# New orders at fourteen places of a hybrid retention and attention layer, and raw token tiles split by VectorE instead of GpSimd

**Profiler page.** How to read it: one execution, slowest core, us unless ns; L and a number is a source line. 1 busy time by engine, 2 the same in 40 slices (tenths; PEclk the granted TensorE clock), 3 DMA queues, 4 the chain that set the end, 5 groups by cost and what they waited for, 6 DMA issues and landing times.

```text
span 449.1 us, 5398 instructions; the slowest of 8 cores (445.9 to 449.1 us)
## 1 busy us (share of the span) xinstructions
PE 422.3 (94%) x2094; PEld 337.3 (75%) x2094; DVE 301.5 (67%) x299; ACT 282.6 (63%) x391; POOL 166.1 (37%) x109
## 2 busy tenths in 40 slices
PE   1899999999999999999988999899999999999896
PEld 1457777688779888887867986787888888878664
DVE  1336636699854599299765544488766655998985
ACT  4278995647852863451899846789735650977750
POOL 2000004164794459154057600459657790000000
PEclk9989999999999999999999999999999999999999
DMA  7999852085764105504664375584474786999921
GB/s 197 333 304 326 306 197 107 0 278 192 234 242 157 54 0 188 187 1 142 246 223 146 140 269 182 199 250 151 145 254 163 246 292 201 315 334 347 350 92 48
DMA packets 18192, 90.22 MB, mean 201 GB/s; under 512 B 2411, under 2 KB 3947, under 8 KB 9206
## 3 DMA queue, kind: packets, MB, share of 16 engines
q1 hardware_dynamic: 17856, 89.76, 58.7%
q10 hardware_dynamic: 310, 0.11, 0.1%
HBM read 87.24 MB, written 2.62 MB: 200 GB/s over the span
## 4 chain that ended last, share of the span: by engine, by line
PE 66%; DVE 15%; ACT 10%; issue 4%; DMA 3%; SPq 0%; DVEq 0%; ACTq 0%
PE ps L1709 48%; PE ps L2061 12%; DVE w_lo L1222 5%; PE ps L1721 4%; ACT w_hi L783 4%; DMA w_raw<-stream_dram 3%; ACT soft L1072 1%; PE ps L1764 1%; DVE p_lo L1603 1%; DVE w_lo L1228 1%; DVE own_raw L1290 1%; DVE xs L1292 1%; DVE opT_raw L1582 1%; DVE opT_raw L1573 1%; ACT soft L1096 1%
## 5 line engine op out<-in xcount | busy, mean ns | idle before, releaser
L1222 DVE TENSOR_TENSOR w_lo<-w_raw,w_hi 128x2048 fp32r<-128x2048 f32 x43 | 108.2, 2538 | 6.6 <-ACT w_hi L783 6.6
L783 ACT CAST w_hi<-w_raw 128x2048 fp32r<-128x2048 f32 x56 | 105.8, 1910 | 10.0 <-PE ps L1709 7.4
L690 POOL TENSOR_TENSOR w_lo<-w_raw,w_hi 128x2048 fp32r<-128x2048 f32 x13 | 62.0, 4767 | 118.6 <-ACT w_hi L783 118.6
L1709 PE MATMUL ps<-w_hi,own_hi 128*128 128x512 f32 x120 | 48.7, 406 | 2.9 <-DVE w_lo L1222 1.3
L1709 PE MATMUL ps<-w_hi,own_lo 128*128 128x512 f32 x120 | 46.9, 391 | 0.0
L1709 PE MATMUL ps<-w_lo,own_hi 128*128 128x512 f32 x120 | 46.8, 390 | 0.0
L766 POOL TENSOR_TENSOR hn_lo<-hn_raw,hn_hi 128x512 fp32r<-128x512 f32 x20 | 34.0, 1719 | 23.9 <-ACT hn_hi L1137 23.9
L1709 PE MATMUL ps<-w_hi,hx_hi 128*128 128x512 f32 x80 | 33.3, 417 | 2.4 <-DVE hx_lo L1306 2.4
L1709 PE MATMUL ps<-qp_hi,hx_hi 128*128 128x512 f32 (+1 forms) x88 | 32.6, 371 | 0.0
L1709 PE MATMUL ps<-qp_lo,hx_hi 128*128 128x512 f32 (+1 forms) x88 | 32.5, 370 | 0.0
L1709 PE MATMUL ps<-qp_hi,hx_lo 128*128 128x512 f32 (+1 forms) x88 | 32.5, 370 | 0.0
(11 more groups left out here) (256 smaller groups left out, 992.4 us busy)
## 6 DMA issues: line engine op xcount, KB each, us to landing
w_raw<-stream_dram SPq DMA_DIRECT2D x62, 1024.0 KB, 6.6
ada<-ada_dram SPq DMA_DIRECT2D x8, 1024.0 KB, 18.2
xh<-tokens_dram SPq DMA_DIRECT2D x10, 512.0 KB, 11.5
hn_raw<-tokens_dram SPq DMA_DIRECT2D x16, 256.0 KB, 3.1
c_rows<-xh SPq DMA_DIRECT2D x2, 512.0 KB, 3.3
cT_rows<-xh SPq DMA_DIRECT2D x2, 512.0 KB, 3.6
xs<-cT_rows SPq DMA_DIRECT2D x2, 512.0 KB, 3.9
hn_raw<-c_rows SPq DMA_DIRECT2D x4, 256.0 KB, 6.0
```

Of the source, the lines that this page charges most:

```text
L690: pool.tensor_tensor(w[SLOT[n]][1][:], w_raw(n), w_high(n).bitcast(F32), ALU.subtract).then_inc(w_lo_pool, 1)
L783: act.copy(w_high(n), w_raw(n)).then_inc(w_hi, 1)
L1222: dve.tensor_tensor(w[SLOT[n]][1][:], w_raw(n), w_high(n).bitcast(F32), ALU.subtract).then_inc(w_lo_dve, 1)
L1709: ins = pe.matmul(out, stat[a], mov[b], start=start and k == 0 and i == 0, stop=stop and k == len(terms) - 1 and i == 2)
```

**Starting point.**

| | before |
|---|---|
| median of 3 runs | 452.39 us |
| profiled execution | 450.9 us, its span 449.1 us |
| TensorE busy | 422.3 us (94%) |
| VectorE busy | 301.5 us (67%) |
| ScalarE busy | 282.6 us (63%) |
| GpSimd busy | 166.1 us (37%) |
| DMA, mean | 201 GB/s |

**Reference program.**

```python
def trunk_layer(x, ctx, c, c_ctx, norm_w, w_ada, b_ada, w_in, ret_log2_decay,
                q_norm_w, k_norm_w, w_o_ret, w_o_att, w_out, update_ctx):
    shift, scale, gate = adaln_params(c, w_ada, b_ada)
    shift_c, scale_c, gate_c = adaln_params(c_ctx, w_ada, b_ada)
    hx = rms_norm(x, norm_w) * (1 + scale[:, None]) + shift[:, None]
    hc = rms_norm(ctx, norm_w) * (1 + scale_c) + shift_c
    px = hx @ w_in
    ret_k, ret_v, att_k, att_v, ret_q, ret_g, att_q, att_g, mg_ret, mg_att = split_cols(px, IN_SPLITS)
    ...
    y_ret = retention_branch(ret_q, kx, vx, ret_g, log_gamma, ctx_states)   # rms_norm per head, * silu(ret_g)
    y_att = gqa_block_attention(qxa, k_all, v_all) * jax.nn.silu(att_g)
    out = merge_branches(y_ret, y_att, mg_ret, mg_att, w_o_ret, w_o_att, w_out)
    return x + gate[:, None] * out
```

**Change tried.** Several instructions stand at another place in their engine's list. In the units, VectorE makes the low part of the raw token tile, one unit ahead of its use, and two weight pieces more are split by VectorE and not by GpSimd. The last output product is made in two halves of 256 columns, stored each by itself. The mean and the epsilon of the head norm go into ScalarE's square root. The bias product of the modulation stands ahead of the weight products.

```diff
@@ -103,8 +103,8 @@
-POOL_LO = ({N_RQ, N_RQ + 2, N_WK, N_AQ} | {n for n in range(N_GATED + 4, N_RG) if (n - N_GATED) % 3} | {N_RG}
-           | {n for n in range(N_RG + 2, N_WV) if (n - N_RG) % 2})
+POOL_LO = ({N_RQ, N_RQ + 2, N_WK, N_AQ} | {n for n in range(N_GATED + 4, N_RG) if (n - N_GATED) % 3}
+           | {n for n in range(N_RG + 4, N_WV) if (n - N_RG) % 2})
@@ -533,6 +534,8 @@
+
+        OUT_PARTS = (slice(0, W), slice(W, 3 * W // 2), slice(3 * W // 2, 2 * W))
@@ -667,15 +670,16 @@
             sp.dma_start(x_own[:], tokens[0]).then_inc(x_own_in, 16)
-            for ch in range(2):
-                sp.wait_ge(res_done, ch + 1)
-                sp.dma_start(out[:, ch * W:(ch + 1) * W], res[:, ch * W:(ch + 1) * W]).then_inc(stored, 16)
-            sp.wait_ge(stored, 32)
+            for i, at in enumerate(OUT_PARTS):
+                sp.wait_ge(res_done, i + 1)
+                sp.dma_start(out[:, at], res[:, at]).then_inc(stored, 16)
+            sp.wait_ge(stored, 16 * len(OUT_PARTS))
...
+            pool.memset(eps[:], EPS)
             pool.memset(nw_wide[:], 0.0).then_inc(zeroed, 1)
@@ -761,9 +765,6 @@
             for m in range(UNITS):
-                pool.wait_ge(hn_hi, m + 1)
-                hi, lo, raw = hn[m % HN]
-                pool.tensor_tensor(lo[:], raw[:], hi[:].bitcast(F32), ALU.subtract).then_inc(hn_lo, 1)
                 if m == 2:
@@ -870,8 +871,7 @@
                 hi_kvw(N_KV, half)
-            for i in range(2):
-                high_x(i, 0)
+                high_x(half, 0)
             squares(1)
@@ -936,6 +936,9 @@
                     kv_rows_out(i - 1)
+                if i == 7:
+                    c_row(2)
+                    c_row(3)
                 high_x(i + 1)
@@ -957,8 +960,6 @@
                 elif i == 7:
-                    c_row(2)
-                    c_row(3)
                     squares(9)
@@ -978,10 +979,11 @@
             kv_rows_out(NI - 1)
-            hi_w(N_WK + 2)
             for h in range(RH):
-                for half in range(2):
-                    qn_half(h, half)
+                qn_half(h, 0)
+                if h == 0:
+                    hi_w(N_WK + 2)
+                qn_half(h, 1)
                 if h == 0:
@@ -1042,12 +1044,13 @@
+            hi_w(N_AG + 3)
             loop_memory_free(act)
...
-            hi_w(N_AG + 3)
+            act.copy(v_hi[:], v_raw[:]).then_inc(v_hi_done, 1)
             act.wait_ge(q_turned, 1)
@@ -1063,7 +1066,6 @@
             high_k(1)
-            act.copy(v_hi[:], v_raw[:]).then_inc(v_hi_done, 1)
@@ -1106,13 +1108,15 @@
                     high_s(0)
+                elif u == AH - 1:
+                    high_s(u - 1)
                 normed(u)
...
                     hi_w(N_GATED + last + AHEAD)
-                elif u > 1:
+                elif 1 < u < AH - 1:
                     high_s(u - 1)
@@ -1167,8 +1171,8 @@
             def root_y(h):
-                act.wait_ge(o_ms, h + 1)
-                act.activation(stat_o[:, 1, h:h + 1], stat_o[:, 1, h:h + 1], ACT.Sqrt).then_inc(o_rms, 1)
+                act.wait_ge(o_squared, h + 1)
+                act.activation(stat_o[:, 1, h:h + 1], stat_o[:, 0, h:h + 1], ACT.Sqrt, bias=eps[:], scale=1.0 / RDV).then_inc(o_rms, 1)
@@ -1189,17 +1193,16 @@
             squares_y(2)
+            root_y(2)
             high_late(9)
-            root_y(2)
             high_y(1)
-            high_late(10, 11)
+            high_late(10, 11, 12)
             squares_y(3)
-            high_late(12)
             root_y(3)
             high_y(2)
-            high_late(13, 14)
+            high_late(13, 14, 15)
             high_y(3)
-            high_late(15, 16)
+            high_late(16)
@@ -1349,12 +1352,12 @@
             ada_sum(0)
-            lo_kvw(N_KV, 0)
             ada_col(0)
             raw_x(0, 0)
-            lo_kvw(N_KV, 1)
+            lo_kvw(N_KV, 0)
             low_x(0, 0)
             raw_x(1, 0)
+            lo_kvw(N_KV, 1)
             low_x(1, 0)
@@ -1460,10 +1463,10 @@
             lo_w(N_WK + 1)
+            lo_w(N_WK + 2)
+            lo_w(N_WK + 3)
+            low_qp(0)
             norm_k(range(4, 7))
-            lo_w(N_WK + 2)
-            low_qp(0)
-            lo_w(N_WK + 3)
             low_qp(1)
@@ -1505,8 +1508,8 @@
                 elif o == 10:
+                    lo_w(N_AG + 1)
                     rotate_q()
-            lo_w(N_AG + 1)
             masked(8)
@@ -1596,6 +1599,12 @@
+            def low_hn(m):
+                dve.wait_ge(hn_hi, m + 1)
+                hi, lo, raw = hn[m % HN]
+                dve.tensor_tensor(lo[:], raw[:], hi[:].bitcast(F32), ALU.subtract).then_inc(hn_lo, 1)
+
+            low_hn(0)
             for m in range(UNITS):
@@ -1605,15 +1614,18 @@
                     ins.then_inc(p_lo_done, 1)
+                if m + 1 < UNITS:
+                    low_hn(m + 1)
                 if m == 1:
                 if m == SPREAD_AT + 1:
+                    lo_w(SIDE_AT[m])
                     for ch in range(2):
...
                     ctx_op(m // T)
-                if m in SIDE_AT:
+                if m in SIDE_AT and m != SPREAD_AT + 1:
                     lo_w(SIDE_AT[m])
@@ -1630,8 +1642,6 @@
             def norm_y(h):
-                dve.wait_ge(o_squared, h + 1)
-                dve.tensor_scalar(stat_o[:, 1, h:h + 1], stat_o[:, 0, h:h + 1], 1.0 / RDV, EPS, ALU.mult, ALU.add).then_inc(o_ms, 1)
                 dve.wait_ge(o_rms, h + 1)
@@ -1664,11 +1674,11 @@
             gate_y(2)
-            low_late(10, 11)
+            low_late(10, 11, 12)
             norm_y(3)
             low_y(2)
-            low_late(12, 13, 14)
+            low_late(13, 14)
             low_y(3)
@@ -1694,10 +1704,12 @@
             dve.wait_ge(x_own_in, 16)
-            for ch in range(2):
-                wait_used(dve, AT[("wout", ch, 1)])
-                at = slice(ch * W, (ch + 1) * W)
-                step.then(dve.tensor_tensor(res[:, at], ps[:, 2 + ch, :], gate_bc[:, at], ALU.mult))
+            for i, at in enumerate(OUT_PARTS):
+                if i == 1:
+                    dve.wait_ge(out_done, 2)
+                else:
+                    wait_used(dve, AT[("wout", i // 2, 1)])
+                step.then(dve.tensor_tensor(res[:, at], ps[:, 2 + i, 0:at.stop - at.start], gate_bc[:, at], ALU.mult))
                 dve.tensor_tensor(res[:, at], res[:, at], x_own[:, at], ALU.add).then_inc(res_done, 1)
@@ -1757,17 +1769,17 @@
                     pe.wait_ge(cols_out, m - 1)
+                if n >= 2:
+                    pe.wait_ge(brow_in, 16)
+                    pe.matmul(ps[0:COLS, bank, :], inj[:], b_scale[:, (n - 2) * W:(n - 1) * W], start=True, stop=False)
                 for k in range(KT):
...
                     ins = pe.matmul(ps[COLS * g:COLS * (g + 1), bank, :], c_wide[:, k, :], ada_block(n)[:, k, :],
-                                    start=k < 4, stop=k >= 4 and (g > 0 or n < 2))
+                                    start=k < 4 and (g > 0 or n < 2), stop=k >= 4)
                     if m == 0 and k == 3:
                         keep_busy(8)
-                if n >= 2:
-                    pe.wait_ge(brow_in, 16)
-                    ins = pe.matmul(ps[0:COLS, bank, :], inj[:], b_scale[:, (n - 2) * W:(n - 1) * W], start=False, stop=True)
                 ins.then_inc(ada_used, 1)
@@ -1816,10 +1828,10 @@
             kv_half(0, 0)
+            kv_quarter(1, 0, 0)
             ada_rows(1)
-            kv_quarter(1, 0, 0)
+            kv_quarter(1, 0, 1)
             ada_cols(1)
-            kv_quarter(1, 0, 1)
             turn_x(2)
@@ -2132,14 +2144,22 @@
+            def last_columns(kh, i):
+                n, at = AT[("wout", 1, kh)], slice(i * W // 2, (i + 1) * W // 2)
+                wait_lo(pe, n)
+                return passes(ps[:, 3 + i, 0:W // 2], [(both(zT, lambda v: v[:, 4 * kh + k, :]), both(piece(n, k), lambda v: v[:, at]))
+                                                       for k in range(4)], start=kh == 0, stop=kh == 1)
+
...
             turn_z(1)
-            project(AT[("wout", 1, 0)], 3, zT)
+            last_columns(0, 0)
+            last_columns(0, 1).then_inc(w_used, 1)
             pe.wait_ge(zT_lo, 2)
-            for ch in range(2):
-                project(AT[("wout", ch, 1)], 2 + ch, zT)
+            project(AT[("wout", 0, 1)], 2, zT)
+            last_columns(1, 0).then_inc(out_done, 1)
+            last_columns(1, 1).then_inc(w_used, 1)
```

More of the change, by code:

```diff
@@ L230, in build_program @@
         sum_bc = sb(held, "sum_bc", [P, W])
+        eps = sb(held, "eps", [P, 1])
         with ExitStack() as a:
@@ L430, in build_program @@
                              "side_out", "side_att"))
-        o_squared, o_ms, o_rms, y_done, y_turned, yT_hi, yT_lo = (
-            sem(n) for n in ("o_squared", "o_ms", "o_rms", "y_done", "y_turned", "yT_hi", "yT_lo"))
+        o_squared, o_rms, y_done, y_turned, yT_hi, yT_lo = (
```

(1 more changed line is left out.)

**Predicted.** TensorE was taken to bound the kernel nearly everywhere, busy 422.3 of 449.1 us. Gains summed to 5.5 us, less 0.5 us for waits that only move on: 5.0 us, giving 447.4 us, range 444.6 to 450.6 us.

**Effect.** Change in run time: -0.29%.

The changed kernel takes 450.73 us (median of 22 runs) where the kernel before takes 451.99 us beside it: a ratio of 0.9971, with a 95% interval of 0.9959 to 0.9983, or 1.3 us less. A forecast of 5.0 us less stands against it, and the median lies just above the range's upper end of 450.6 us. Some executions of these kernels took 485 to 504 us; the medians count them, and the ratios leave them out.

The account below looks back on a forecast made before the run.

Parts of the forecast that it names:

- The attention: Values' copy (2.23 us) leaves the chain ahead of the first exponential, last head's transposed scores split before its scaling: 2.0 us gained.
- The start: Bias product ahead of the wait for weights, token tile scaled before the first piece's split: 1.0 of 2.4 us gained.
- a way to a slower kernel: TensorE starts sooner, idles some 2 us, runs at lower clock; VectorE holds up first units: 454 us; chance of slower 0.06.
- The units: VectorE takes over the raw token tiles, with room for twenty more subtractions: 0.5 us gained at first units, nothing lost.
- The middle: Rows of the modulation and query-key weights, with the waits for low halves between them: 0.8 us gained.
- The late order: The late order of splits: 0.5 us gained.
- The end: Last multiply, 0.70 us, and the add behind it, taken as equally long, act on half the columns: 0.7 us gained.
- waits that only move on: Deduction of 0.5 us from the summed gains of 5.5 us, for waits that move elsewhere.

**Why the prediction was wrong.**

The direction was right and the size was not: 5.0 us less was forecast, 1.3 us was measured (ratio 0.9971, interval 0.9959 to 0.9983). The main cause is that some of the moves made TensorE wait anew: the earlier copy of the values, the bias product ahead of the weights, the token tiles handed to VectorE, and a quarter of the first products moved ahead of the modulation rows. In the two traces three stretches in which these waits stand got 9.2 us longer, and others got 9.6 us shorter. With these four moves undone the kernel took 445.64 us, 0.9845 of the kernel before, though with a wide interval (0.9793 to 0.9898).

- **The attention, forecast at 2.0 us gained.** The step that the copy of the values leaves the chain ahead of the first exponential was right: that stretch (to the first turned head) fell from 4.9 to 2.7 us, and the loop and its end fell by 1.5 us more. What it missed is who waits for the copy. GpSimd makes the values' low part from it, 5.65 us, and with an earlier copy it does so beside VectorE's splits of two gate pieces. These took 9.03 us instead of 4.48 us, TensorE waited 3.1 us and ran at a granted clock of 0.91 around it, and the stretch ahead of the turned gates grew by 4.8 us, from 15.1 to 19.9 us. With the copy alone put back the kernel took 448.22 us against 450.58 us for the changed kernel on the same chip. This is the largest single loss. Making GpSimd's instruction later instead only moved the collision: the stretch ahead of the gates fell to 15.05 us, and the attention loop grew from 56.4 to 60.1 us.

- **The start, forecast at 1.0 us gained.** It lost 3.25 us. The failed step is that the bias product "now goes ahead of the wait for the weights": I took the bias row to be there. It is a transfer of 4 KB, issued at 4.17 us behind others on ScalarE's queue, and it landed at 12.5 us, 3.2 us after TensorE could have used it. Before, TensorE waited 1.7 us for the first weights and began with them at 11.0 us. The other half of the step held: TensorE's waits for the low half of the hidden states fell from 2.4 to 1.4 us. With the bias product alone put back the start was 2.1 us shorter and the kernel took 448.7 us, 0.9897 of the kernel before. The other 1.15 us are not settled. A new wait of 1.15 to 1.2 us for the scaled token tile stands there on all eight cores; it goes away on all eight when the moved quarter of the first products is put back too, but the start got only 0.55 us shorter then, while TensorE's waits for the modulation weights grew. The forecast had also named a way to a slower kernel, in which TensorE runs dry behind its first products and its clock falls. That is seen in part: TensorE idles 1.15 and 0.58 us ahead of the second half of the weights, and on two of eight cores, the two with the longest spans, its next eight products then stand 0.43 us apart, not 0.23 us (on core 0 from 36.95 us, with a granted clock of 0.79 to 45 us). On the other six cores the same products stand 0.23 us apart behind the same idle time, and in the kernel before the slowest core had such a stretch as well, behind a wait of 1.83 us; so a loss by the clock is not shown for the start. The Trainium skill, TensorE: Matmul & The Clock Gate, "What's actually happening", has activity as what releases the higher of two clocks; the traces agree in so far as each slow stretch named here comes behind idle time, and they show that the same idle time can also pass without one.

- **The units, forecast at 0.5 us gained and nothing lost.** From the first unit to the spreading of the gate behind the third, 1.15 us was lost on the median core and nothing on two others. "VectorE has room for twenty more subtractions" was true, and it was the wrong question. Its list runs in order, and a tile taken one unit ahead stopped it until ScalarE had the tile's high part, 1.55 us on the slowest core, with a 0.42 us multiplication behind it that TensorE's first unit needed; TensorE waited 1.66 us for it. With the tiles back on GpSimd the stretch was 10.9 to 11.0 us on all eight cores and the kernel took 449.21 us against 450.58 us, though these two intervals overlap. Swapping the multiplication ahead of the tile alone freed most cores but not all: another result of VectorE was then late, by 1.1 us at most. From 320 to 380 us TensorE was idle for 0.00 us before and after, as forecast.

- **The middle, forecast at 0.8 us.** 2.65 us came: 1.1 us up to the first turned query-keys, where the modulation rows are copied earlier, and 1.55 us from there to the column sums, where query-key weights and a gate piece are split earlier. The gain came where it was forecast, and the size was put too low; TensorE's waits there (0.9, 0.6, 0.6 and 0.4 us in the kernel before) sum to 2.5 us.

- **The late order, forecast at 0.5 us.** The stretch up to the first turned merged half got 2.5 us shorter. Three waits of TensorE for splits there, 1.6 us in all, are gone, and one for the merged half fell from 0.5 to 0.3 us; the forecast took 0.5 us for all of it, less than the longest of these waits (0.7 us). The root of the head norm changed in the same stretch, and no run tells the two apart.

- **The end, forecast at 0.7 us.** 0.75 us came, with the last multiply and add at 0.43 and 0.42 us on half the columns.

So the forecast had two errors that partly cancel: gains of 9.6 us where 5.5 us were counted, and losses of 9.3 us where 0.5 us was taken off for waits that only move on. No run took out only the moves that gain, so those rest on the two traces' stretches.

**What to carry to other kernels.**

Before an instruction is moved ahead, look at both sides of it: when its input really lands, and what its result sets off on a third engine, at what time, and beside what. An engine with spare time is not an engine that can take work ahead of need; if its list runs in order, each early item is a place where it may stop with urgent work behind it. And when a collision is shown, moving one side of it is not yet a repair: find a stretch where nobody needs what it holds up.

**What the runs showed of the hardware.**

- GpSimd's subtraction of 128x2560 and VectorE's of 128x2048 did not overlap here, with all inputs in SBUF: 9.03 us for two instead of 4.48 us, 6.29 us for one instead of 2.28 us. GpSimd pays too when it comes second (7.66 us instead of 5.65 us). VectorE's maximum over 128x1280 in PSUM took 1.49 us both beside that instruction and without it.
- A row of 4 KB took 8.4 us from its issue to its landing, in a stretch where large loads keep the DMA engines 0.89 busy. Small did not mean early.
- Contention that TensorE does not wait for cost nothing: with GpSimd in the units VectorE's low part of the scores takes 1.54 us instead of 0.69 us, and that kernel is no slower.
- The start alone spreads over 1.9 to 3.7 us between the cores of one execution, as much as the largest of these edits wins; most later stretches between marks on TensorE are steady to 0.1 to 0.3 us and show what the total hides.
